# Attention scores of the second mixers from each head's own rows instead of zeroed copies of q

### What is the reference?

```python
def moba_attention(q, k, v, bias_tab): ...            # 4 heads, width 64, scale 64 ** -0.5
    logit_own = jnp.einsum('hqd,hkd->hqk', qc, k_own) + bias_tab[:, rel_bucket(rel_own)]
    logit_own = jnp.where(rel_own >= 0, logit_own, NEG_INF)
    ...
def diff_attention(q, k, v, bias_tab, lam, subln_g, lam_init):
    q = q * dq ** -0.5                                # dq = 32, two maps m for each of 4 heads
    ...
        logits = jnp.einsum('bhmqd,bhmsd->bhmqs', qc, k) + bias[None, :, None]
        logits = jnp.where(rel >= 0, logits, NEG_INF).astype(jnp.float32)
        p = jax.nn.softmax(logits, axis=-1)
        a = (p[:, :, 0] - lam * p[:, :, 1]).astype(v.dtype)
```

### Which lines change?

The four heads of a region are formed together: first the 128-key product of all four heads, then their four biases, then the same for 256 keys. A product reads only the head's own 64 or 32 rows of `qT2` and `kT2`. The waits for the four banks stand ahead of all of it, and each bank is signalled at its last bias. ScalarE stores q once. The scratch gets a buffer of its own.

```diff
-        qM2 = sb("qM2", [P, 4, 2, S])
+        qT2 = sb("qT2", [P, 2, S])
+        ysq2 = sb("ysq2", [P, NT, 256])
...
-            def softmax_scores(k, key, b, q, kk, head):
-
-                o = bank[b]
-                pe.wait_ge(free[b], use(key, b))
-                mm(o[:, 0:P], q[:, 0:P], kk[:, 0:P], start=True, stop=False)
-                mm(o[:, 0:P], C("flip"), biasT[:, head, P:2 * P], start=False, stop=True)
-                mm(o[:, P:3 * P], q[:, P:2 * P], kk, start=True, stop=False)
-                mm(o[:, P:3 * P], C("flip"), biasT[:, head, :], start=False, stop=True).then_inc(full[b], 1)
+            def softmax_scores(k, keys, width, r, heads):
+
+                for i in range(4):
+                    pe.wait_ge(free[X[i]], use((k, keys[i]), X[i]))
+                for cols, at_, keys_at in ((slice(0, P), slice(0, P), slice(P, 2 * P)), (slice(P, 3 * P), slice(P, 2 * P), slice(0, S))):
+                    for i in range(4):
+                        s, ks = slice(width * i % P, width * i % P + width), slice(0, at_.stop)
+                        mm(bank[X[i]][:, cols], qT2[s, r(i), at_], kT2[s, r(i), ks], start=True, stop=False)
+                    for i in range(4):
+                        last = mm(bank[X[i]][:, cols], C("flip"), biasT[:, heads[i], keys_at], start=False, stop=True)
+                        if at_.start > 0:
+                            last.then_inc(full[X[i]], 1)
...
-                    for h in range(4):
-                        softmax_scores(k, (k, f"as{h}"), X[h], qM2[:, h % 2, h // 2, :], kT2[:, h // 2, :], h)
+                    softmax_scores(k, [f"as{h}" for h in range(4)], 64, lambda h: h // 2, range(4))
...
-                    for i in range(4):
-                        softmax_scores(k, (k, f"ds{4 * r + i}"), X[i], qM2[:, i, r, :], kT2[:, r, :], 4 + 2 * r + i // 2)
+                    softmax_scores(k, [f"ds{4 * r + i}" for i in range(4)], 32, lambda i: r, [4 + 2 * r + i // 2 for i in range(4)])
...
-                    for m in range(2 if pos == 2 else 4):
-                        last = go(qM2[:, m].rearrange("p a b -> p (a b)"), bank[X[0]][:, :], ACT.Copy,
-                                  scale=C("halfs", m, 1) if pos == 2 else C("quarter", m, 1))
-                    last.then_inc(free[X[0]], 1)
+                    evac(0, X[0], qT2[:, :, :].rearrange("p a b -> p (a b)"), bank[X[0]][:, :], scale=0.125 if pos == 2 else 32 ** -0.5)
...
-                        sumsq(yv, qM2[:, 0], HD, small[:, 48:56].rearrange("p (t h) -> p t h", t=2), T["d_ss"])
+                        sumsq(yv, ysq2[:, :, :], HD, small[:, 48:56].rearrange("p (t h) -> p t h", t=2), T["d_ss"])
```

More of the change, by code:

```diff
@@ L62, in constants @@
         ("halfs", (j // 64 == np.arange(2)[None]) * 0.125),
-        ("quarter", (j // 32 == np.arange(4)[None]) * 32 ** -0.5),
         ("experts", np.zeros((P, 1)) + np.arange(NE)[None]),
```

### What does the profiler show before the change?

The page is one execution under the profiler, slowest core; times in us unless marked ns, Lnnn a source line. Parts: engine busy times, 40 slices in busy tenths (PEclk is TensorE's granted clock), DMA queues, the critical chain, the costliest instruction groups (busy, mean ns, idle before and its releaser), DMA issues.

```text
span 2629.2 us, 32330 instructions
## 1 busy us (share of the span) xinstructions
PE 2553.7 (97%) x11956; PEld 2112.6 (80%) x11956; DVE 1800.9 (68%) x1679; ACT 1528.5 (58%) x1587; POOL 246.5 (9%) x210
## 2 busy tenths in 40 slices
PE   6999999999999999999999998999999999999997
PEld 5888788788878878878888886788888888888876
DVE  4476754546685554565545457888898888898897
ACT  5455444454555454545445453777777777777766
POOL 1401200041220000020000004000000000000060
PEclk8999999999999999999999998999999999999999
DMA  5444555444455564445554445899999999999995
GB/s 216 136 152 144 176 187 183 161 146 157 146 175 178 189 206 144 154 167 176 192 186 150 146 168 177 332 368 387 373 384 379 375 382 375 380 368 388 370 367 222
DMA packets 90564, 635.25 MB, mean 242 GB/s; under 512 B 10477, under 2 KB 10853, under 8 KB 15472
## 3 DMA queue, kind: packets, MB, share of 16 engines
q1 hardware_dynamic: 85104, 617.42, 63.6%
q0 software_dynamic: 4896, 16.09, 1.7%
q10 hardware_dynamic: 480, 0.59, 0.1%
HBM read 626.58 MB, written 7.48 MB: 241 GB/s over the span
## 4 chain that ended last, share of the span: by engine, by line
PE 89%; DVE 4%; ACT 4%; issue 3%; DMA 0%; DVEq 0%; SPq 0%; ACTq 0%
PE bank L714 12%; PE bank L716 12%; PE bank L715 12%; PE bank L1185 7%; PE bank L1187 7%; PE bank L1186 7%; PE bank L1166 4%; PE bank L1168 4%; PE bank L1167 4%; PE bank L729 3%; PE bank L703 3%; PE bank L731 3%; PE bank L730 3%; ACT w_hi L1268 1%; DVE w_lo L1664 1%
## 5 line engine op out<-in xcount | busy, mean ns | idle before, releaser
L1664 DVE TENSOR_TENSOR w_lo<-raw,w_hi 128x2048 fp32r<-128x2048 f32 x586 | 1359.9, 2322 | 535.2 <-ACT w_hi L1268 522.6
L1268 ACT ACTIVATE w_hi<-raw 128x2048 fp32r<-128x2048 f32 x586 | 1122.3, 1916 | 284.2 <-PE bank L731 102.0
L714 PE MATMUL bank<-w_hi,xhi 128*128 128x512 f32 x1456 | 580.5, 399 | 13.8 <-DVE w_lo L1664 8.1
L716 PE MATMUL bank<-w_lo,xhi 128*128 128x512 f32 x1456 | 570.0, 392 | 0.0
L715 PE MATMUL bank<-w_hi,xlo 128*128 128x512 f32 x1456 | 569.2, 391 | 0.0
L1185 PE MATMUL bank<-w_hi,xhi 128*128 128x512 f32 x896 | 360.1, 402 | 7.2 <-DVE jobs_i L2238 5.1
L1187 PE MATMUL bank<-w_lo,xhi 128*128 128x512 f32 x896 | 351.2, 392 | 0.0
L1186 PE MATMUL bank<-w_hi,xlo 128*128 128x512 f32 x896 | 350.2, 391 | 0.0
L714 PEld LDWEIGHTS bank<-w_hi,xhi 128*128 128x128 f32 x1456 | 275.1, 189 | 70.8 <-issue 13.2
L716 PEld LDWEIGHTS bank<-w_lo,xhi 128*128 128x128 f32 x1456 | 274.6, 189 | 58.8
L715 PEld LDWEIGHTS bank<-w_hi,xlo 128*128 128x128 f32 x1456 | 275.1, 189 | 54.0
(11 more groups left out here) (365 smaller groups left out, 2615.7 us busy)
## 6 DMA issues: line engine op xcount, KB each, us to landing
raw<-in_wexpert SPq DMA_DIRECT2D x337, 1024.0 KB, 4.9
raw<-in_wdense SPq DMA_DIRECT2D x249, 1024.0 KB, 4.9
expert_rows<-y POOLq DMA_DIRECT2D x7, 512.0 KB, 4.5
expert_rows<-back POOLq DMA_DIRECT2D x3, 512.0 KB, 3.8
x<-in_x SPq DMA_DIRECT2D x2, 512.0 KB, 4.9
biasT<-bias_rows POOLq DMA_DIRECT2D x1, 1024.0 KB, 6.6
normal_rows<-hrow POOLq DMA_DIRECT2D x1, 1024.0 KB, 7.3
out<-hrow SPq DMA_DIRECT2D x2, 512.0 KB, 2.7
```

The costliest lines, as they stand in the source:

```text
L714: mm(bank[banks[t]][:, :], xhi[:, k0 + k, tok], wh, start=start and k == 0, stop=False)
L716: last = mm(bank[banks[t]][:, :], xhi[:, k0 + k, tok], wl, start=False, stop=stop and k == 3)
L1268: return nc.scalar.activation(dst, src, f, **kw)
L1664: V.tensor_tensor(lo[:, c % RAW, :], raw[:, c % RAW, :], hi[:, c % HI, :].bitcast(F32), ALU.subtract).then_inc(lo_ready, 1)
```

### How long did it take before?

| | |
|---|---|
| median of 3 runs | 2631.57 us (2630.91 to 2633.28) |
| the profiled execution | 2630.82 us, span 2629.2 us, granted clock 0.991 |
| TensorE matmul / weight load | 2553.7 us (97%) / 2112.6 us (80%) |
| VectorE | 1800.9 us (68%) |
| ScalarE | 1528.5 us (58%) |
| chain that ended last | TensorE 89%, VectorE 4%, ScalarE 4%, issue 3% |
| second mixers, 1425 to 1540 us | TensorE 115.0, VectorE 57.9, ScalarE 54.9 us, clock 1.00 |
| copies of q, one | ScalarE, 0.69 us |

### What did the forecast say?

The prediction took TensorE's own queue as the limit in six score regions. Each had 0.76 us off and 0.72 us on, about -0.2 us in all; it forecast 2631.0 us, range 2625.5 to 2636.5.

### Faster or slower?

Change in run time: -0.25%.

The kernel after takes 2624.47 us (median of 8 runs, 2619.49 to 2626.58), the kernel before 2630.27 us in as many runs on the same chip (2628.00 to 2633.28). The ratio is 0.9975, with a 95% interval of 0.9965 to 0.9985: faster by a quarter of a per cent, 5.8 us between the medians. The time lies 1.0 us under the predicted range.

The account below looks back on a forecast made before the run.

Parts of the forecast that it names:

- What bounds the kernel there: Six regions of scores: TensorE is the limit, busy all 115.0 us between 1425 and 1540 us; only its own queue counts.
- The step that failed: Wide products of four heads: passes of one head share rows and order holds, so 8 steps become 5, 0.66 us off.
- The narrow products: 128-column products of four heads, about 0.88 us per region: hardly gain, perhaps 0.1 us, as if weight load set the pace.
- The price of a change of rows: Leaving and re-entering the full array: 0.36 us per round trip, two trips per region, so 0.72 us on.
- Softmax: After a region's scores: first head's scores finished some 2.5 us later, softmax ends about 1 us later, absorbed before TensorE needs it.
- The sum: All six regions: 0.76 us off and 0.72 us on in each, about -0.2 us in total.
- full overlap of all heads: Rival for the score regions: all heads side by side, some 2626 us; no own chance, faster by over 0.2% had 0.14.

### Why was the prediction wrong?

A region here is the stretch in which TensorE forms the scores of four heads: four products for 128 keys (narrow), four biases, four products for 256 keys (wide), four biases. There are six. TensorE runs each plain fp32 product as two instructions, its passes, so four products are eight passes. A step is a stretch in which one pass runs, or several side by side.

**What bounds the kernel there: right.** TensorE's own queue was named as the limit of the six regions, and neither trace has a wait of TensorE between 980 and 1120 us or between 1400 and 1540 us, where the regions lie. Nearly all of the gain is TensorE time in these regions: 5.7 us by the two traces, of 5.8 us between the medians.

**The main cause of the gain.** Products of heads in different rows of the array run side by side, both passes of each plain fp32 product and their weight loads too. Eight passes need 4 steps where a head has 64 rows, and 2 steps where it has 32. From the first product to the first bias the four narrow products take 0.65 us on 64 rows and 0.43 us on 32, against 0.89 us on full rows in the same order, and the wide ones 1.06 and 0.64 us against 1.73; 0.2 us of each partial figure are gaps. A region on full rows spends 2.62 us in products (half of four times 1.31 us, the time of a head). Side by side that falls by 1.31 us on 64 rows and by 1.97 us on 32. Changing from full to partial rows and back, twice per region, puts 0.8 us on. What is left by this estimate is 0.51 us in two regions and 1.17 us in four; the traces show 0.53 and 1.16. It takes both halves of the change: with the new order but zeroed copies on full rows the kernel took 2631.36 us against 2631.09 (ratio 1.0003), and with own rows but head by head it took 2654.23 us (ratio 1.0086). The second of these has the fewer copies on ScalarE and the new scratch buffer as well, so they are not the gain.

**The step that failed.** The prediction said that the two passes of a head share their rows and that matmuls keep their order, so that "only the second pass of a head can then run beside the first of the next, so 8 steps become 5", 0.66 us off the wide products of every region, whether it has 64 or 32 rows. Measured are 4 and 2 steps: 0.86 and 1.3 us off the wide ones. In the kernel after, passes of heads in different rows start 0.006 to 0.007 us apart. With the block attention's heads issued as 0, 2, 1, 3, so that neighbours share rows, the region still took 4.77 us against 4.76, in one execution and in both layers of it. So in the two orders tried it was the number of passes in each group of rows that counted, not which product followed which in the queue. The Trainium skill says in "TensorE: Matmul & The Clock Gate", Part 3, that row tiles run side by side, and there the trace agrees. The same page has it in Part 2 that matmuls stay in program order. Had each product started only after the one ahead of it in the queue, heads 2 and 1 alone could have run side by side, and that region would have taken 5.41 us by an estimate of six steps; the measurement decides.

**The narrow products were mis-sized too.** The prediction gave them 0.1 us, because elsewhere in the kernel before 16 matmuls on 64 rows, those of the pooling, came 0.11 us apart, as if the weight load set the pace. These are the 16 passes of 8 products, not 16 products as it says, and all lie in the same rows, so they can't show what different rows do. Loads into different rows start 0.006 to 0.007 us apart in the trace after, and the narrow products lose 0.44 us on 64 rows and 0.66 us on 32.

**The price of a change of rows: right in kind, a little small.** The prediction took 0.36 us for going over to partial rows and back, from the same pooling matmuls. With one such trip per region instead of two the regions became 0.40 us shorter, 4.36 and 3.72 us. The Trainium skill's "TensorEngine Tiling (Array Packing)", Tiling Modes, says that a change of mode drains TensorE; the trace agrees, with a gap of 0.1 us ahead of each first matmul after a change (0.32 us from the last full matmul to the first product, where two full matmuls are 0.23 apart) and another behind it.

**Softmax: absorbed, as said, and smaller.** The prediction expected it to end about 1 us later, counted from the first score. In the first region (64 rows) ScalarE starts its last exponential 6.93 us after the first score where it was 6.45 us: 0.5 us later. In the second (32 rows) VectorE starts its reciprocal 7.02 us after it (1066.48 after 1059.46) where it was 7.14 us (1070.59 after 1063.45): 0.1 us earlier. The first bank reaches VectorE 2.0 and 1.4 us later than before (the prediction said 2.5), but the banks then come 0.43 us apart instead of 1.31. No wait of TensorE came of it.

**The sum.** The prediction's terms add up to about -0.2 us, and -5.8 us was measured. With the measured terms (1.31 us off and 0.8 on in two regions, 1.97 off and 0.8 on in four) the same sum gives -5.7 us. The rival that had the mechanism, full overlap of all heads, was priced at 2626 us, but it stood as the unlikely end of the range. The distance from the range is in part the starting point: the prediction went out from a median of three runs, 2631.57 us, where that of eight is 2630.27. The forecast of 2631.0 us also lies 0.3 us under what its own sum gives from there.

### What carries over to other kernels?

Where a contraction uses 64 or 32 rows, filling the array with zeros took 2 or 4 times the steps in this kernel; give every head its own rows, and issue the heads of different rows together. As an estimate, count the passes in each group of rows (all groups had equally many here) and add 0.2 us for every change between full and partial rows. A product alone between two full ones loses (0.41 us for 0.22), so batch them, if possible all of a region in one stretch. When a small gap decides the sign of a sum, measure it on matmuls in different rows; a series of products in the same rows says nothing about how the others overlap.

### What was not expected of the hardware?

The order within the batch made no difference: heads 0, 2, 1, 3 gave 4.77 us, heads 0, 1, 2, 3 gave 4.76 us. What in TensorE lets a later product start ahead of an earlier one that shares rows with a running one, and how far it looks ahead, was not tried. One hint is in the distances: two passes of a pair start 0.006 to 0.007 us apart when their products are neighbours in the queue, and 0.013 us when a third product stands between them. That would fit products handed on in the order of the queue, one each 0.0065 us, of which each then waits for its own rows alone; this is a reading of two orders and not shown.

With own rows but head by head, the records count TensorE busy all the time, and still the granted clock fell from 1.00 to the lower level within a region of the first layer (mean 0.52 from 1070 to 1074.5 us), which then took 10.4 us instead of 8.4. The other region on 32 rows in the first layer had the same (10.3 us), while the two in the second layer, with the same instructions, kept the full clock and took 8.4 us. Full busy time in the records, which count a matmul's way through the array as busy, is therefore no guarantee of the full clock; what TensorE had done before it fell was a stretch of short products with a gap of 0.1 us at each side of a change of rows. Why only two of these four regions lost the clock is open.
